# Summing the squared taps of two token tiles on VectorE before TensorE's column sum

**Trace summary.** How to read it: one execution, slowest core, us unless ns; L and a number is a source line. 1 busy time by engine, 2 the same in 40 slices (tenths; PEclk the granted TensorE clock), 3 DMA queues, 4 the chain that set the end, 5 groups by cost and what they waited for, 6 DMA issues and landing times.

```text
span 1479.7 us, 21495 instructions
## 1 busy us (share of the span) xinstructions
PE 1337.8 (90%) x8923; PEld 1042.7 (70%) x8923; DVE 750.4 (51%) x1455; ACT 468.3 (32%) x940; POOL 34.5 (2%) x57
## 2 busy tenths in 40 slices
PE   7999999999999996777699999999999999876677
PEld 6778888866888863444478888888678898543345
DVE  6887987668832330200239868774896224010002
ACT  3633577353101320210044336762620022110002
POOL 7000000000000000000010000000000000000000
PEclk9999999999999998899899999999999999988789
DMA  9754555432276399999955454444204836999984
GB/s 238 189 134 132 181 140 143 106 129 86 83 258 222 143 383 419 421 419 419 379 184 171 113 151 120 138 136 149 93 29 161 336 115 280 408 418 419 421 351 191
DMA packets 168617, 333.26 MB, mean 225 GB/s; under 512 B 39081, under 2 KB 125687, under 8 KB 145730
## 3 DMA queue, kind: packets, MB, share of 16 engines
q1 hardware_dynamic: 165794, 326.65, 61.6%
q0 software_dynamic: 2144, 4.59, 1.3%
q10 hardware_dynamic: 576, 0.57, 0.1%
HBM read 328.76 MB, written 4.06 MB: 225 GB/s over the span
## 4 chain that ended last, share of the span: by engine, by line
PE 69%; DMA 20%; DVE 7%; ACT 2%; issue 1%; SPq 1%; DVEq 0%; ACTq 0%
PE psum L1749 44%; DMA wide<-in_moe_w_up 19%; PE psum L2180 7%; PE psum L1816 2%; PE psum L2114 2%; PE psum L2013 2%; PE psum L1976 1%; PE psum L1839 1%; PE psum L1803 1%; PE psum L2170 1%; PE psum L2209 1%; PE psum L2202 1%; PE psum L2045 1%; PE psum L1850 1%; DVE arena L1332 1%
## 5 line engine op out<-in xcount | busy, mean ns | idle before, releaser
L1749 PE MATMUL psum<-hT,ring 128*128 128x256 f32 x2464 | 542.2, 380 | 1.3 <-DVE hT L1206 1.3
L1749 PEld LDWEIGHTS psum<-hT,ring 128*128 128x128 f32 x2464 | 463.4, 189 | 76.6 <-issue 13.3
L2180 PE MATMUL psum<-wide,arena 128*32 128x256 f32 x1024 | 82.7, 494 | 99.2 <-DMA wide<-in_moe_w_up 99.2
L1640 DVE TENSOR_TENSOR arena<-arena,psum 128x256 f32<-128x256 f32 x16 | 9.8, 610 | 255.6 <-PE psum L2180 255.6
L2180 PEld LDWEIGHTS psum<-wide,arena 128*32 128x32 f32 x1024 | 39.2, 141 | 141.1 <-DMA wide<-in_moe_w_up 104.0
L1749 PE MATMUL psum<-wide,ring 128*128 128x256 f32 x512 | 113.2, 380 | 0.0
L725 ACT ACTIVATE arena<-psum 128x512 f32<-128x512 f32 (+2 forms) x76 | 41.2, 553 | 212.8 <-PE psum L1749 165.5
L1749 PEld LDWEIGHTS psum<-wide,ring 128*128 128x128 f32 x512 | 96.5, 190 | 14.2 <-issue 1.6
L998 ACT ACTIVATE arena<-psum 128x512 f32<-128x512 f32 x32 | 19.1, 597 | 264.2 <-PE psum L2170 264.2
L1332 DVE TENSOR_TENSOR_SCAN arena<-s_col,arena 128x256 f32<-128x256 f32 x128 | 81.1, 675 | 0.1
L1661 DVE COPY rope_t<-psum 128x512 f32<-128x512 f32 x16 | 11.1, 692 | 116.5 <-PE psum L2202 116.5
(11 more groups left out here) (388 smaller groups left out, 1982.0 us busy)
## 6 DMA issues: line engine op xcount, KB each, us to landing
ring<-in_w_in SPq DMA_DIRECT2D x64, 1024.0 KB, 5.8
wide<-in_moe_w_up SPq DMA_DIRECT2D x14, 4096.0 KB, 23.9
ring<-in_moe_w_down SPq DMA_DIRECT2D x48, 1024.0 KB, 18.2
gates<-in_moe_w_gate SPq DMA_DIRECT2D x32, 1024.0 KB, 19.5
ring<-in_s_w_glu SPq DMA_DIRECT2D x8, 1024.0 KB, 5.1
ring<-in_w_mix_out SPq DMA_DIRECT2D x8, 1024.0 KB, 5.0
ring<-in_xa_w_kv SPq DMA_DIRECT2D x8, 1024.0 KB, 7.0
memT<-in_moe_w_down SPq DMA_DIRECT2D x8, 1024.0 KB, 18.3
```

What stands on the lines that cost most here:

```text
L1749: ins = pe.matmul(out, w[:, k, c0:c0 + m], rhs[:, k, :], start=k == 0, stop=k == nk - 1)
L2180: ins = pe.matmul(psum[rows, b, 0:FF], hg[:, k, rows], weights(e, k), start=k == 0, stop=k == KT - 1)
```

**Old kernel.**

- median of three runs: 1482.04 us (1481.33 to 1483.62)
- the profiled execution: 1481.7 us
- its span: 1479.7 us
- TensorE matmul busy: 1337.8 us (90%), 8923 instructions
- TensorE weight load busy: 1042.7 us (70%)
- VectorE busy: 750.4 us (51%), 1455 instructions
- ScalarE busy: 468.3 us (32%)
- mean granted TensorE clock: 0.963
- share of the chain that ended last: TensorE 69%, DMA 20%, VectorE 7%, ScalarE 2%

**Reference program.**

```python
def hyena_filters(seqlen, w1, b1, w2, b2, w3, freq):
    ...
    fwd, bwd = filt[:, :, 0], filt[:, :, 1]
    k = jnp.concatenate([fwd, jnp.zeros_like(fwd[:1]), bwd[:0:-1]], axis=0)
    k = k * lax.rsqrt(jnp.sum(k * k, axis=0, keepdims=True) + EPS)
    return jnp.fft.rfft(k, axis=0)

def mixer_hyena(p_h, conv_w, f_w1, f_b1, f_w2, f_b2, f_w3, f_freq, bias, w_out):
    v, x1, x2 = jnp.split(short_conv(p_h, conv_w), 3, axis=-1)
    k_f = hyena_filters(p_h.shape[1], f_w1, f_b1, f_w2, f_b2, f_w3, f_freq)
    z = x1 * fft_conv(v, k_f[:, 0], bias[0])
    z = x2 * fft_conv(z, k_f[:, 1], bias[1])
    return z @ w_out
```

**Patch.** VectorE adds the second token tile of `k_sq` to the first, and TensorE sums the first alone, with four calls for a filter in place of eight. The number of VectorE's counted steps in a layer rises by two.

```diff
-VECTOR_STEPS = 388
+VECTOR_STEPS = 390
...
                     step(v.tensor_tensor(k_sq, k_fb[o][:, 0], k_fb[o][:, 0], ALU.mult))
                     link(v.tensor_tensor(spec[:, 0:2], k_fb[o][:, 1], k_fb[o][:, 1], ALU.mult))
-                    result("k_sq", v.tensor_tensor(k_sq, k_sq, spec[:, 0:2], ALU.add))
+                    link(v.tensor_tensor(k_sq, k_sq, spec[:, 0:2], ALU.add))
+                    result("k_sq", v.tensor_tensor(k_sq[:, 0], k_sq[:, 0], k_sq[:, 1], ALU.add))
...
                     for ch in range(WT):
-                        for t in range(TT):
-                            ins = pe.matmul(b[:, ch:ch + 1], k_sq[:, t, ch * P:(ch + 1) * P], ones[:, 0:1], start=t == 0, stop=t == TT - 1)
+                        ins = pe.matmul(b[:, ch:ch + 1], k_sq[:, 0, ch * P:(ch + 1) * P], ones[:, 0:1], start=True, stop=True)
                     finish(ins)
```

**Forecast.** In the filters' spectra, the prediction took the wait between TensorE and VectorE to decide: VectorE's lateness adds 0.5 us in layer 0 and 1.2 us in layer 1, +1.7 us in all, giving 1483.7 us, range 1481.0 to 1487.0.

**Effect.** The edit hardly moved the run time (+0.28%).

The changed kernel takes 1487.06 us (median of 11 runs, 1486.06 to 1488.83); the kernel before, timed beside it, takes 1483.28 us (11 runs, 1481.07 to 1485.06). The ratio is 1.0028, with a 95% interval of 1.0019 to 1.0036: by the ratio 4.2 us slower, 2.8 to 5.3 us. The profiled execution has a span of 1484.9 us.

The account below looks back on a forecast made before the run.

Parts of the forecast that it names:

- forecast of no change: Whole kernel: +1.7 us, or 0.11%, inside the bound of 0.2%; chance of staying within 0.2% was 0.74.
- The addition's size: Filters' spectra: one dependent VectorE addition of 128x512 per filter costs about 0.66 us with the gap.
- TensorE's saving on no path: First filter of each layer: the 0.92 us removed saves nothing, since TensorE's next transform waits for ScalarE's copies.
- Layer 1 loses VectorE's lateness in full: Layer 1, before the inverse transform: TensorE already waits for VectorE there, so the whole 1.2 us goes on.
- Layer 0 loses 0.5 us: Layer 0, inverse transform: VectorE 1.2 us later makes TensorE wait and start about 0.5 us later, despite arriving 0.9 us earlier.
- its way to a slower kernel: TensorE's transforms: new pauses of about 1.4 and 2.8 us could each bring a half-clock stretch, for 1487 us; slower, 0.19.
- Nothing added outside the stages: Rest of the kernel: no loss added; the expert weights' transfers in the last stage possibly take up part of +1.7 us.

**Why the forecast of no change was wrong, and what the time went to.**

The forecast was 1.7 us more, 1483.7 us: 0.5 us in layer 0, 1.2 us in layer 1, and nothing added elsewhere. The changed kernel took 4.2 us more (2.8 to 5.3 us). Below, a layer's stage is the stretch from TensorE's first transform of the filters to its turn of the second signal. The joint step in it is the inverse transform of the first convolution (L2045), which needs TensorE free and VectorE's spectrum and merge done.

**The main cause: the addition lies on VectorE's chain, and that chain sets when TensorE can go on.** With only the addition put in and TensorE's products left as they were, the kernel took 1.0029 times the time before (1.0017 to 1.0042), as the whole change did (1.0028). With only TensorE's products halved it took 1.0002 times (0.9993 to 1.0011). A further addition for each filter brought it to 1.0054 (1.0040 to 1.0067). In the profiles the two stages account for 1.84 or 3.35 us of the loss; for the rest see the end of this section.

**The addition's size: mis-sized slightly.** The prediction took 0.66 us for each, half of a pair of like instructions in the timeline (1.30 us). The two of such a pair overlap; the new addition and what follows it don't: it lasts 0.69 us, and the next instruction starts 0.73 us after it did. Two in a layer are 1.46 us, less some 0.12 us in which VectorE had waited for ScalarE's copy: 1.34 us, where the prediction had 1.2. The Trainium skill's page "VectorE: DVE Perf Modes", section "The TRN2 errata — SBUF-src ops pay a fixed extra latency per instruction", gives a float32 `tensor_tensor` add (N + 151)/0.96 ns; the estimates from it are 0.69 us for 512 and 1.22 us for 1024 columns. This trace agrees, with 0.69 and 1.22 to 1.23 us.

**TensorE's saving on no path: right for the time, not in full for the first filter.** The products of a filter fell from 1.84 to 0.95 us. Behind the first filter ScalarE's table load, which follows its own last copy, took most of the difference up: TensorE's pause before the next transform rose from 0.69 to 1.41 us, and the transform started 0.17 us earlier within the stage. That and the second filter's saving went into the pause before the inverse transform, which VectorE ends.

**Layer 1 loses VectorE's lateness in full: right.** The stage took 34.18 us before and 35.52 us after, 1.34 us more.

**Layer 0 loses 0.5 us: the first step that failed, in one of two executions.** The prediction took every instruction at the duration it had before. Before, TensorE came last at the inverse transform in layer 0, by about 0.9 us, only because its transform at 350 us had run partly at the half clock, 1.2 of 2.4 GHz (5.35 us in place of 3.70). The start of the inverse transform moved by 0.48 us against the stage's start, as forecast, though partly by luck: VectorE was 1.34 us later and not 1.2, and TensorE's first weight load now stood 0.04 us ahead of the products and not 0.21. In the profiled execution of the changed kernel the half clock came at the inverse transform itself (5.44 us in place of 3.73), behind a pause of 3.03 us, and nothing hid it: the stage grew by 2.01 us, from 34.97 to 36.98. In a second execution of the changed kernel the half clock lay at the earlier transform again, VectorE's chain covered it, and the stage took 35.53 us, 0.51 to 0.56 us more than in the two profiles before. With TensorE's products halved, no addition and no half clock, the stage took 34.19 us. So a fall at the earlier transform cost 0.8 us where TensorE set the pace (34.97 less 34.19), next to nothing behind the longer VectorE chain (35.53 against 35.52 in layer 1), and 1.46 us at the inverse transform (36.98 less 35.52). The prediction had this as its way to a slower kernel, at 1487 us, with a chance of 0.19.

On where the clock falls, the Trainium skill's page "TensorE: Matmul & The Clock Gate", section "What's actually happening", says that the chip's watch on TensorE's activity runs free of the kernel, so that the transition point varies from run to run. The two profiles of the changed kernel agree that it varies: one fell at 350 us, one at 372 us. That the longer pause brings the fall wasn't shown. Against it, layer 1 had the same pause (3.04 us) and its inverse transform ran in 3.81 us. For it, with one more addition the pauses were 4.49 and 4.50 us, and the inverse transform ran partly at the half clock in both layers (6.41 and 5.44 us).

**Nothing added outside the stages: the second step that failed; its cause is open.** The prediction allowed the transfers of the experts' weights only to take part of the loss up. The two stages together grew by 3.35 us in one pair of profiles (2.01 + 1.34) and by 1.84 us in the other (35.53 + 35.51 against 35.02 + 34.18), and in that second pair, where both stages did nearly what was forecast, the span still grew by 4.3 us. From the second signal's turn of layer 0 to the first transform of layer 1 it took 687.1 and 687.4 us in the two profiles before, and 688.7 and 689.0 us in the two after. That growth lies, to within 0.1 us, in layer 0's streaming of the experts' weights, from the first to the last gather of tokens: 187.92 and 188.17 us before, 189.55 and 189.82 us after. Layer 1's streaming took 189.03 and 189.10 us before, 189.45 and 189.83 us after.

Whether the addition causes this isn't shown. Against it, with TensorE's products alone halved layer 0's streaming took 188.96 us too, 0.8 to 1.0 us over before, without any addition. For it, the five profiles with the addition (189.17 to 190.07 us) all lie above the three without (187.92 to 188.96 us). The time at which the streaming begins doesn't order them by itself: it took 189.82 us when it began at 529.87 us, and 188.96 us when it began at 530.26 us. The rounds of the streaming, the first ones apart, took mostly 30.2 to 31.1 us but now and then 28.6 us. In layer 0 one of them was short in both profiles before and none in the two of the changed kernel; in layer 1 it was the other way round, and the changed kernel's streaming was still the longer one, so the short rounds don't explain it either. Single profiles also differ in what no edit touched: the filters' stage began anywhere from 342.54 to 346.50 us in the eight profiles.

**What to carry to other kernels.**

Moving work from one engine to another pays only if the giving engine sets the pace where the work is, and what sets the pace is read from the wait in front of the next joint step, not from the busy share: TensorE was 90% busy over the span and still had time to spare here, VectorE 51% and had none in this stage. Price a dependent vector instruction by its own duration and the gap behind it, not by half of an overlapped pair. Where one engine comes last only by a stretch at the half clock, count on both cases: that stretch may lie elsewhere in the next execution, and on the path. And where a forecast is a few microseconds, set it beside what single profiles differ by in parts that the change doesn't touch: here up to 4.0 us ahead of the stage, and about 2 us in the experts' streaming of layer 0.

**What the runs showed of the hardware that was not expected.**

- One-column float32 products are not free of charge: each of the two instructions of a product takes about 0.11 us (0.95 us for eight, 1.84 us for sixteen), with the weight loads beside them busy for 0.86 and 1.75 us of it; and yet removing half of the products changed nothing that could be measured (1.0002 times the time).
- Two vector additions of 128x512 from SBUF of which neither needs the other take 1.29 us together, where one alone lasts 0.69 us: the second starts 0.6 us after the first. Where the next instruction waits for the addition, it starts 0.73 us after it.
- A pause of 1.41 us on TensorE before the same transform was followed by a full clock (3.70 us) in one execution of the changed kernel and by a partly halved one (5.40 us) in the other; in the kernel before, 0.69 us was followed by a partly halved one in both profiles (5.35 and 5.40 us).
